# Grouped heads of an encoder layer: the norm's weights in the rope tables, the rope ahead of the norm

### What is the reference?

```python
def _rmsnorm(x, g):
    x32 = x.astype(jnp.float32)
    y = x32 * lax.rsqrt(jnp.mean(x32 * x32, axis=-1, keepdims=True) + EPS)
    return (y * g.astype(jnp.float32)).astype(x.dtype)

def _rotate(x, cos, sin):
    half = x.shape[-1] // 2
    x1 = x[..., :half].astype(jnp.float32)
    x2 = x[..., half:].astype(jnp.float32)
    return jnp.concatenate([x1 * cos - x2 * sin, x1 * sin + x2 * cos], axis=-1).astype(x.dtype)

def _axial_rope(x, cos_r, sin_r, cos_c, sin_c):
    h = HEAD_DIM // 2
    return jnp.concatenate([_rotate(x[..., :h], cos_r, sin_r), _rotate(x[..., h:], cos_c, sin_c)], axis=-1)
...
    h = _rmsnorm(x, norm_mix_g)
    proj = jnp.einsum('bsd,de->bse', h, w_in)
    dq, dk, dv, gq, gk, gv = jnp.split(proj, SPLITS, axis=-1)
...
    gq = _rmsnorm(gq.reshape(B, S, GQA_HEADS, HEAD_DIM), gqa_q_norm_g)
    gq = gq.reshape(B, S, GQA_KV_HEADS, GQA_GROUP, HEAD_DIM).transpose(0, 2, 3, 1, 4)
    gq = _axial_rope(gq, cos_r, sin_r, cos_c, sin_c)
    gk = _rmsnorm(gk.reshape(B, S, GQA_KV_HEADS, HEAD_DIM), gqa_k_norm_g).transpose(0, 2, 1, 3)
    gk = _axial_rope(gk, cos_r, sin_r, cos_c, sin_c)
    gv = gv.reshape(B, S, GQA_KV_HEADS, HEAD_DIM).transpose(0, 2, 1, 3)
    g_out = _gqa_attention(gq, gk, gv)
...
```

### What does the change do?

The weights of the two head norms are multiplied into the axial tables once, at unit 2 (`gain_tables`, six products of VectorE). POOL turns a grouped tile by those tables straight after its squares are taken, ahead of the roots. `head_norm` is then one product, by the root alone, after the rope, in the step list one tile later. The values are split in a step of their own (`values`), after the roots. TensorE transposes a grouped tile two projections on, not three. The steps of unit 5's two tiles are placed anew among the first rounds of grouped attention.

```diff
@@ -100,7 +100,8 @@
 
 def attention_steps():
 
-    steps, unturned, unroped, turned_now = [], [], [], []
+    steps, unturned, turned_now = [], [], []
+    unnormed = []
     for i in range(W_PIECES):
         steps += [("w_hi", 0, i), ("w_lo", 0, i)]
         if i == 0:
@@ -147,10 +148,8 @@
             steps.append(("x_sum", unit_tiles(0)[2]))
         if u in DIFF_UNITS:
             steps.append(("rope", u, t))
-        else:
-            unroped.append((u, t))
         unturned.append((u, t))
-        if len(unturned) > (2 if unturned[0][0] in DIFF_UNITS else 3):
+        if len(unturned) > 2:
             steps.append(("qk", *unturned.pop(0)))
             turned_now.append(steps[-1][1:])
         if u not in DIFF_UNITS:
@@ -166,6 +165,8 @@
             low = [("w_lo", u + 1, i) for i, s in enumerate(w_lo) if s == slot]
             project(u, t)
             steps += [] if u else [*(("qk_low", *turned_now.pop(0)) for _ in turned_now[:]), *low]
+            if unnormed:
+                steps.append(("head_norm", *unnormed.pop(0)))
             if u == 1 and 2 <= slot < 2 + MEM_TILES:
                 steps.append(("x_sum", NK + slot))
             if u == 1 and slot in (4, 7):
@@ -181,6 +182,7 @@
                 steps += [z for z in diff_slice(u - 1, slot) if z[0] != "turn" and z[0] != "mix"]
                 steps += [*(("qk_low", *turned_now.pop(0)) for _ in turned_now[:])]
                 steps += [z for z in diff_slice(u - 1, slot) if z[0] == "turn" or z[0] == "mix"]
+                steps += [] if u in DIFF_UNITS else [("head_add", u, t)]
                 steps += low
                 steps += diff_first(u - 1, slot)
             steps += [("w_hi", u + 1, i) for i, s in enumerate(w_hi) if u and s == slot]
@@ -188,22 +190,21 @@
                 steps.append(("lambdas", slot - 2))
             if u == 1 and slot == 6:
                 steps.append(("axial",))
+            if u == 2 and slot == 4:
+                steps.append(("gain_tables",))
             if u not in DIFF_UNITS:
-                steps.append(("head_add", u, t))
-            if len(unroped) > 1:
-                steps.append(("rope", *unroped.pop(0)))
-            if u not in DIFF_UNITS:
-                steps.append(("head_root", u, t))
+                steps += [("rope", u, t), ("head_root", u, t), ("values", u, t)]
+                unnormed.append((u, t))
     last = DIFF_HEADS - 1
     q_first, q_second = ((GQA_Q_UNIT, t) for t in Q_TILES)
     def turn_keys(name):
         return [("qk", *name), ("qk_low", *name)]
 
-    steps += [*turn_keys(unturned.pop(0)), ("rope", *unroped.pop(0)), ("proj", *q_first), *diff_late(last, 0), *turn_keys(unturned.pop(0))]
-    steps += [("sumsq", last - 1), ("mem_load",), ("block_hi", 0), ("block_lo", 0), ("proj", *q_second), *diff_late(last, 1), *turn_keys(unturned.pop(0))]
-    steps += [*(("head_" + part, *q_first) for part in ("sums", "add", "root")), ("spread", last - 1)]
+    steps += [*turn_keys(unturned.pop(0)), ("head_norm", *unnormed.pop(0)), ("proj", *q_first), *diff_late(last, 0), *turn_keys(unturned.pop(0))]
+    steps += [("sumsq", last - 1), ("mem_load",), ("block_hi", 0), ("block_lo", 0), ("proj", *q_second), *diff_late(last, 1)]
+    steps += [("head_sums", *q_first), ("head_add", *q_first), ("rope", *q_first), ("head_root", *q_first), ("spread", last - 1)]
     steps += [(part, b) for b in (1, 2) for part in ("block_hi", "block_lo")] + [("mem", 0, q) for q in range(QUARTERS)]
-    steps += [("rope", *q_first), *diff_late(last, 2)]
+    steps += diff_late(last, 2)
 
 
     scores = 2 * GQA_HEADS
@@ -237,13 +238,13 @@
         if i < scores:
             steps.append(("combine", DIFF_HEADS + i // 2, i % 2))
         if i == 2:
-            steps.append(("rope", *q_second))
+            steps.append(("head_norm", *q_second))
         steps.append(quarter[1])
         if late and group == GROUPS - 1:
             steps.append(("out", mixing))
         steps.append(quarter[2])
-        if i in (1, 3):
-            steps += turn_keys((q_first, q_second)[i // 2])
+        if i in (2, 3):
+            steps += turn_keys((q_first, q_second)[i - 2])
         if turns:
             steps.append(("turn", turning, a + 1))
         steps.append(quarter[3])
@@ -252,8 +253,10 @@
         if late and group == GROUPS - 1 and (mixing - DIFF_HEADS) % 2:
             steps.append(("mixed", DIFF_HEADS + (mixing - DIFF_HEADS) // 2))
         if i == 0:
-            steps += [("sumsq", last), *(("head_" + part, *q_second) for part in ("sums", "add", "root"))]
-        if i == 2:
+            steps += [("head_norm", *q_first), ("head_sums", *q_second), ("head_add", *q_second)]
+        if i == 1:
+            steps += [("rope", *q_second), ("head_root", *q_second), ("sumsq", last)]
+        if i == 3:
             steps.append(("spread", last))
         if 1 <= i <= DIFF_HEADS:
             steps.append(("mixed", i - 1))
...
@@ -694,7 +697,7 @@
                     g, heads = n - PROJ["proj", GQA_UNIT, Q_TILES[0]], 6 if u == GQA_Q_UNIT else 2
                     pool.wait_ge(head_summed, g + 1)
                     if g:
-                        pool.wait_ge(head_scaled, g)
+                        pool.wait_ge(head_normed, g)
                     nc.gpsimd.tensor_scalar(head_rstd[0:r, 0:heads], head_ms[0:r, 0:heads], 1.0 / HD, EPS, ALU.mult, ALU.add).then_inc(head_mean, 1)
                     pool.wait_ge(head_mean, g + 1)
                     nc.gpsimd.tensor_tensor(head_rstd[0:r, 0:heads], head_rstd[0:r, 0:heads], neg_half[0:r, 0:heads],
@@ -709,11 +712,13 @@
                     else:
                         g = n - PROJ["proj", GQA_UNIT, Q_TILES[0]]
                         if g == 0:
-                            pool.wait_ge(axial_in, 32)
-                        pool.wait_ge(head_normed, g + 1)
+                            pool.wait_ge(tables_ready, 6)
+                        pool.wait_ge(head_squared, g + 1)
                     rope(u, t)
-                    if t < NK:
+                    if u in DIFF_UNITS and t < NK:
                         split_values(u, t)
+                elif kind == "values" and what[1] < NK:
+                    split_values(*what)
                 elif kind == "sumsq":
                     w, = what
                     pool.wait_ge(sub_mean, 2 * w + 2)
@@ -891,7 +896,10 @@
                     u, t = what
                     n, i, r = PROJ[("proj", u, t)], TURNS[("qk", u, t)], rows_of(t)
                     bank = turn_bank(i)
-                    pe.wait_ge(roped, n + 1)
+                    if u in DIFF_UNITS:
+                        pe.wait_ge(roped, n + 1)
+                    else:
+                        pe.wait_ge(head_normed, n - PROJ["proj", GQA_UNIT, Q_TILES[0]] + 1)
                     for b in range(3 if u == GQA_Q_UNIT else 1):
                         ins = nc.tensor.transpose(bank[:, b * P:b * P + r], natural(u, t)[0:r, b * P:(b + 1) * P], ident[0:r, 0:r])
                     ins.then_inc(turned, 1)
@@ -1473,14 +1481,26 @@
                 n, r, heads = PROJ["proj", u, t], rows_of(t), 6 if u == GQA_Q_UNIT else 2
                 return n - PROJ["proj", GQA_UNIT, Q_TILES[0]], r, heads, natural(u, t)[0:r, 0:heads * HD].rearrange("p (h d) -> p h d", d=HD)
 
+            def gain_tables():
+
+
+                dve.wait_ge(axial_in, 32)
+                for which, tiles in ((1, slice(0, NK)), (0, slice(NK, NK + 2))):
+                    n = tiles.stop - tiles.start
+                    cos, sin, g = axial_cos[:, tiles, :], axial_sin[:, tiles, :], head_gain[:, which, :]
+                    nc.vector.tensor_tensor(cos, cos, g.unsqueeze(1).to_broadcast([P, n, HD]), ALU.mult).then_inc(tables_ready, 1)
+                    for side in range(2):
+                        own, other = (slice(z * 16, (z + 1) * 16) for z in (side, 1 - side))
+                        halves = sin.rearrange("p t (j e) -> p t j e", j=2)[:, :, :, own]
+                        factor = g.rearrange("p (j e) -> p j e", j=2)[:, :, other].unsqueeze(1).to_broadcast([P, n, 2, 16])
+                        nc.vector.tensor_tensor(halves, halves, factor, ALU.mult).then_inc(tables_ready, 1)
+
             def head_norm(u, t):
 
                 g, r, heads, x = of_heads(u, t)
+                dve.wait_ge(roped, PROJ["proj", u, t] + 1)
                 dve.wait_ge(head_rstd_done, g + 1)
-                nc.vector.tensor_tensor(x, x, head_rstd[0:r, 0:heads].unsqueeze(2).to_broadcast([r, heads, HD]), ALU.mult).then_inc(head_scaled, 1)
-                dve.wait_ge(head_scaled, g + 1)
-                which = 0 if t in Q_TILES else 1
-                nc.vector.tensor_tensor(x, x, head_gain[0:r, which, :].unsqueeze(1).to_broadcast([r, heads, HD]), ALU.mult).then_inc(head_normed, 1)
+                nc.vector.tensor_tensor(x, x, head_rstd[0:r, 0:heads].unsqueeze(2).to_broadcast([r, heads, HD]), ALU.mult).then_inc(head_normed, 1)
 
             def turn_low(u, t):
```

(8 more changed lines are left out.)

### Where does the old version spend its time?

How to read it: one execution, slowest core, us unless ns; L and a number is a source line. 1 busy time by engine, 2 the same in 40 slices (tenths; PEclk the granted TensorE clock), 3 DMA queues, 4 the chain that set the end, 5 groups by cost and what they waited for, 6 DMA issues and landing times.

```text
span 610.9 us, 14472 instructions; the slowest of 8 cores (602.7 to 610.9 us)
## 1 busy us (share of the span) xinstructions
PE 558.8 (91%) x4502; PEld 542.7 (89%) x4502; DVE 433.8 (71%) x866; ACT 355.0 (58%) x779; POOL 242.6 (40%) x480
## 2 busy tenths in 40 slices
PE   1888999999998698899999899899999999999993
PEld 1788999999997697799998898899999999999993
DVE  3777674655757739887776657655799999996642
ACT  4687555554566627576665544555666666665540
POOL 3588785786847745622221013500122333320000
PEclk9999999999999969899999989999999999999996
DMA  8661030110101153323523463347366666657731
GB/s 215 215 195 62 28 94 28 54 53 28 53 28 28 62 172 103 105 70 104 160 80 100 113 172 114 96 137 207 112 201 207 206 200 192 202 186 224 220 93 55
DMA packets 25338, 76.01 MB, mean 124 GB/s; under 512 B 3632, under 2 KB 6704, under 8 KB 25136
## 3 DMA queue, kind: packets, MB, share of 16 engines
q1 hardware_dynamic: 25264, 75.09, 40.6%
HBM read 74.24 MB, written 0.84 MB: 123 GB/s over the span
## 4 chain that ended last, share of the span: by engine, by line
PE 56%; DVE 20%; issue 11%; POOL 6%; ACT 2%; DMA 1%; DVEq 1%; SPq 0%; POOLq 0%; ACTq 0%
DVE blk_lo L1538 6%; PE bank L807 6%; PE bank L808 6%; PE bank L809 6%; PE bank L863 6%; DVE conv L1732 4%; PE bank L780 4%; PE bank L782 3%; PE bank L781 3%; PE bank L864 3%; PE turned L926 2%; PE ps_o L953 2%; DVE up L1740 2%; DMA w_raw_first<-in_w_in_units 1%; PE ps_s L780 1%
## 5 line engine op out<-in xcount | busy, mean ns | idle before, releaser
L1538 DVE TENSOR_TENSOR blk_lo<-blk_raw,blk_hi 128x1024 fp32r<-128x1024 f32 (+1 forms) x104 | 125.0, 1205 | 19.5 <-ACT blk_hi L1207 19.1
L1207 ACT CAST blk_hi<-blk_raw 128x1024 fp32r<-128x1024 f32 (+1 forms) x108 | 110.3, 1023 | 26.9 <-PE bank L864 15.0
L807 PE MATMUL bank<-wkv_hi,xk_hi 128*128 128x256 f32 x320 | 94.7, 296 | 12.3 <-DVE xk_lo L1429 11.1
L808 PE MATMUL bank<-wkv_lo,xk_hi 128*128 128x256 f32 x320 | 91.8, 287 | 0.0
L809 PE MATMUL bank<-wkv_hi,xk_lo 128*128 128x256 f32 x320 | 91.8, 287 | 0.0
L807 PEld LDWEIGHTS bank<-wkv_hi,xk_hi 128*128 128x128 f32 x320 | 62.5, 195 | 13.6 <-issue 12.6
L769 POOL TENSOR_TENSOR gated<-conv 128x206 f32<-128x206 f32 x22 | 34.0, 1545 | 84.4 <-DVE conv L1734 72.4
L808 PEld LDWEIGHTS bank<-wkv_lo,xk_hi 128*128 128x128 f32 x320 | 62.7, 196 | 0.7
L780 PE MATMUL bank<-h_hi,blk_hi 128*128 128x208 f32 x224 | 62.8, 280 | 0.0
L809 PEld LDWEIGHTS bank<-wkv_hi,xk_lo 128*128 128x128 f32 x320 | 62.6, 196 | 0.0
L782 PE MATMUL bank<-h_hi,blk_lo 128*128 128x208 f32 x224 | 62.4, 278 | 0.0
(11 more groups left out here) (266 smaller groups left out, 1880.5 us busy)
## 6 DMA issues: line engine op xcount, KB each, us to landing
blk_raw<-in_blocks SPq DMA_DIRECT2D x100, 512.0 KB, 4.6
w_raw<-in_w_in_units SPq DMA_DIRECT2D x20, 384.0 KB, 3.4
x_raw<-in_x_turned SPq DMA_DIRECT2D x8, 512.0 KB, 7.9
blk_raw<-in_blocks SPq DMA_DIRECT2D x8, 384.0 KB, 4.2
w_raw_first<-in_w_in_units SPq DMA_DIRECT2D x4, 384.0 KB, 7.3
x_raw<-in_mem_turned SPq DMA_DIRECT2D x2, 512.0 KB, 5.2
mem_raw<-in_mem_turned SPq DMA_DIRECT2D x1, 1024.0 KB, 6.9
xq_raw<-in_window_turned SPq DMA_DIRECT2D x1, 832.0 KB, 12.1
```

The costliest lines, as they stand in the source:

```text
L807: nc.tensor.matmul(out, x[0][:, k, :], w_hi[:, k, :], start=k == 0, stop=False)
L808: nc.tensor.matmul(out, x[0][:, k, :], w_lo[:, k, :], start=False, stop=False)
L1207: nc.scalar.copy(blk_hi[:, b % RING, 0:k, :], blk_raw[:, b % RAWS, 0:k, :]).then_inc(blk_hi_done, 1)
L1538: nc.vector.tensor_tensor(blk_lo[:, b % RING, 0:k, :], blk_raw[:, b % RAWS, 0:k, :], f32(blk_hi[:, b % RING, 0:k, :]), ALU.subtract).then_ ...
```

### How fast was the old version?

| what | before |
|---|---|
| time, median of 3 runs | 611.28 us (610.1 to 611.61) |
| profiled execution: time, and span of its slowest core (core 7) | 612.45 us, 610.9 us |
| spans of the 8 cores | 602.7 to 610.9 us |
| busy share: TensorE, VectorE, ScalarE, POOL | 91%, 71%, 58%, 40% |
| TensorE busy on core 7, 100 to 130 us | 30.00 of 30.00 us |
| TensorE busy on core 7, 232 to 266 us | 28.72 of 34.00 us |

### What was expected?

TensorE was taken to bound the kernel nearly everywhere. From 611.3 us: less 5 (idle), 5 (clock) and 1 (query rope), plus 2 (memory blocks), gives 602.3 us, between 597 and 608.

### Faster or slower?

Change in run time: +1.5%.

The changed kernel is slower: 620.61 us (619.68 to 622.21) against 611.31 us (610.1 to 611.61), a ratio of 1.0151 with a 95% interval of 1.0134 to 1.0168. Some executions, whatever the kernel, show a lower clock on the cores of one die and take some per cent longer; all medians here leave them out.

A forecast was written before the change was run, and what follows sets the result against it.

The forecast's parts named there:

- With the rope ahead of the norm POOL no longer waits, and its round falls to about 3.4 us, with two softmax scalings beside it: Grouped key projections: POOL's 10.5 us wait for VectorE's norm products goes; rope starts, 4.41 us apart, come about 3.4 apart.
- Some 5 of the 7.45 us go in which TensorE stands idle from 190 to 214.5 us: Grouped key projections: TensorE's waits for POOL's last rope product before transposes shrink, saving some 5 us of idle time.
- Shorter stalls keep the clock, 5 us: Slowest core, 214.5 to 232 us: full clock instead of 0.71 makes 17.2 busy us 12.2, saving 5 us.
- The second query tile's rope off the late chain, 1 us: Second query tile: its rope leaves the late chain, saving about 1 us.
- TensorE comes sooner to the memory blocks and waits, 2 us back: After the last key projection: memory blocks load only then, TensorE arrives sooner, and 2 us of the gain is lost.
- The table products cost next to nothing: Table products run once on VectorE, in a stage where TensorE is full: next to no cost.
- The strongest way to a slower kernel, the earlier turn, near 615 us: Keys transposed one projection sooner: if POOL's round stays near 4.4 us, eight tiles wait, clock falls earlier; slower given 0.06.

### Why was the prediction wrong?

The forecast was 602.3 us; the kernel took 620.61 us, and the direction was wrong.

**The main cause** is POOL's order. With the rope, the roots and the split of a grouped tile moved ahead of the softmax scaling in POOL's list, and nothing else, the changed kernel took 608.77 us, 11.8 us less. The change took a tile's rope off the norm, but put it in the tile's own steps, behind the scaling of a softmax whose scores TensorE had only just begun. POOL stood 9.3 us in front of two such scalings (2.6 before), with a tile behind each that could be turned meanwhile. VectorE's norm products, now the first thing in its next round, stood 15.2 us in all (5.3 before) and held the next row maximum; so two softmaxes ran one after the other through POOL, VectorE and ScalarE, and TensorE stood at the end of the chain. VectorE's part in it was not needed for the loss: with the norm product put behind the row maximum, the maxima came early and the kernel still took 618.89 us. One tile was squared at 180.96 us, and its rope began at 185.88 us, when the scaling ahead of it was done. The Trainium skill, "Perfetto Trace Analysis", section "Tensor Engine Instruction (MATMUL, LD_WEIGHTS)", says that ScalarE, VectorE and GpSimd (POOL) take their instructions strictly in order; the trace agrees, by these 4.9 us of a ready tile.

The forecast gain would not have come without this fault either: with POOL's order mended the kernel was 2.9 us faster than the kernel before beside it (611.72 us), not 9.0.

Point by point:

- *With the rope ahead of the norm POOL no longer waits, and its round falls to about 3.4 us, with two softmax scalings beside it.* This step failed. The wait of 10.5 us for VectorE did go, and on core 6 two ropes with no scaling between them start 3.3 us apart (185.88 and 189.21 us). But the ropes behind the two scalings start 9.6 and 8.8 us after the rope before. The scalings were counted as work beside the round, about 1.1 us each, and not by what they wait for: 5.26 us and 4.06 us in front of them. Before, the tile turned after a scaling was the one of the round before, with a round of slack. The new order took that slack away.
- *Some 5 of the 7.45 us go in which TensorE stands idle from 190 to 214.5 us.* They would not have gone with POOL's order mended either: its slowest core was busy 18.02 of the same 24.5 us, so 6.5 us stayed idle. TensorE then waited 4.2 us for the keys' low part on VectorE and 1.7 us for ScalarE's exponential. The rope's last product ended the waits of the kernel before, but other chains ended nearly as late. The one product saved is a part that held: alone, with the old order, the kernel took 608.7 us, 3.0 us less than the kernel before beside it. The rest of the change, with POOL's order mended, added nothing to this that can be seen (608.77 us).
- *Shorter stalls keep the clock, 5 us.* The clock fell sooner and for longer. On core 7, the slowest before, it was 0.60 from 214.5 to 232 us and 0.88 in the 24.5 us ahead of that, where it had been 0.71 and 1.00. On core 6 it fell once before, between 214 and 226 us, behind a wait of TensorE of 2.81 us; after the change it fell three times, between 194 and 198, 212 and 218, and 222 and 232 us, behind waits of 1.83 us, of 1.54 and 1.64 us, and of 2.06 us. To the end of the query projections the lower clock cost an estimated 8.7 us after and 4.3 before in the same matmuls, while idle time grew by 2.4 us: most of the loss in this stage is TensorE at work at the lower clock, not TensorE standing. Why it fell behind waits that were no longer than the one before isn't shown. With POOL's order mended the clock was 0.96 and 0.76 in these two stretches on the slowest core, so most of the 5 us stayed lost there too. Core 2 of the kernel before, on which the step rests, had not kept the clock throughout: it had 0.93 in the stretch ahead. The Trainium skill, "TensorE: Matmul & The Clock Gate", section "HAM oscillation — how this bites in real kernels", tells of a kernel in which the wait for a DMA after each burst of matmuls put the array back to half rate every time. The trace agrees as far as the clock fell behind waits, but these were for VectorE and none was longer than 2.1 us.
- *The second query tile's rope off the late chain, 1 us.* It came out about so, though no run changed it alone. From the first to the fifth grouped score core 6 took 25.8 us before (237.79 to 263.58) and 24.5 us after (246.72 to 271.24).
- *TensorE comes sooner to the memory blocks and waits, 2 us back.* This was not put to the test, as TensorE came there later. Ahead of the first block's matmul it waited 1.0 us before, after, and with POOL's order mended.
- *The table products cost next to nothing.* Nearly: from 100 to 130 us TensorE on core 6 was busy 29.33 of 30 us, not 30.00, with one wait of 0.7 us for an exponential.
- *The strongest way to a slower kernel, the earlier turn, near 615 us.* The outcome was on that side, but this was not its cause. Turning the keys three projections on again gave back 4.4 us, and none with POOL's order mended (609.45 against 608.77 us). The turn only passed on what came late.

Of the rest, some 3 us lie in the cross attention, where core 6 lost an estimated 4.6 us to a lower clock instead of 1.6, in code that the change leaves alone. Why it fell there more often isn't settled: it also differs between cores of one run (0.89 to 1.00 from 340 to 370 us before).

### What carries over to other kernels?

When a step moves in an engine's list, price not only its length but the wait of whatever now stands ahead of it: here a step of 1.1 us that waited 5.3 us for another chain held a ready tile for 4.9 us. Look for work that is ready, and put it in front of work that waits; here an engine's order alone was worth 11.8 us. The single product was worth 3.0 us, and cutting the dependence of the rope on the norm as well, which the change had set out to do, gave no more that could be seen. Where several chains end at nearly the same time, the wait that the profile names is not what taking it away gives back.

### What did the runs show of the hardware?

A stage can lose more by the clock than by the waits: for 2.4 us more idle time in the same 410 matmuls, TensorE lost some 4.3 us more to the lower clock. And the granted clock falls in unlike places on different cores that run the same program: from 214.5 to 232 us after the change core 2 had 0.80 and core 7 0.60. A product of POOL's own value split, 128 by 64, took 0.31 to 0.37 us, but 1.30 us at 192.68 and 1.04 us at 209.79 us on core 6 after the change, both times while VectorE's long combination of two softmaxes (1.43 us from 192.38, 1.28 us from 209.18) was running; what they share wasn't tried.
